# All causal masks as TensorE products of 64 rows, in a hybrid attention block on eight cores

### What does this kernel compute?

```python
for start in range(0, s_len, Q_BLOCK):           # Q_BLOCK = 128
    z = einsum('bqhd,bkhd->bhqk', qb, kb) * dh ** -0.5
    mask = s_idx[None, :] < t_idx[:, None]       # strictly causal
    log_fail = where(mask, log_sigmoid(-z), 0.0)
    after = cumsum(log_fail, axis=3, reverse=True) - log_fail
    a = where(mask, exp(log_sigmoid(z) + after), 0.0)
    outs.append(einsum('bhqk,bkhd->bqhd', a, vb))
# around it: RMSNorm, input projection, pooling mixer, output projection,
# MLP with squared relu, gated per-layer embedding
```

### What does the change do?

The `mask` items of VectorE and their data (MK, 1024 numbers per partition) are gone. The mask products now stand ahead of the scores of every first step, and use 64 rows instead of 32; rows 32 to 63 are zeros. The product that closes a sequence reads all 128 rows instead of rows 96 to 127. The one row VE, which lay in row 0 of LV, gets a place of its own, since row 0 of LV is now read and must stay zero.

```diff
@@ make_plan @@
             elif kind in ("val", "score", "sig", "loc", "e"):
-                if kind == "loc" and part == 0 and STEPS[k][2] == 0 and STEPS[k][0] in MASKED_LATER:
-                    plan.items += [("mask", k, 0), ("mask", k, 1)]
                 plan.items.append((kind, k, part))
@@ build_program @@
-        VE = LV
+        VE = MS[:, 6936:7448].bitcast(F16)
...
-        MK = MS[:, 6936:7960].bitcast(F16).rearrange("p (j t) -> p j t", j=8)
...
             load_xt(1)
-            e0.dma_start(out=MK, in_=masks.rearrange("p (j t) -> p j t", j=8)).then_inc(d_msk, 16)
             for hh in range(2):
-                e0.dma_start(out=MKA[32 * hh:32 * hh + 32, :], in_=maskmm[:, 0:128]).then_inc(d_mmk, 16)
-                e0.dma_start(out=MS[32 * hh:32 * hh + 32, 8960:9856], in_=maskmm[:, 128:1024]).then_inc(d_mmk, 16)
+                e0.dma_start(out=MKA[64 * hh:64 * hh + 64, :], in_=maskmm[:, 0:128]).then_inc(d_mmk, 16)
+                e0.dma_start(out=MS[64 * hh:64 * hh + 64, 8960:9856], in_=maskmm[:, 128:1024]).then_inc(d_mmk, 16)
@@ tensor_program, score @@
-                    add = t == 0 and s not in MASKED_LATER
+                    add = t == 0
                     if add:
                         e.wait_ge(d_mmk, 64)
                         for hh in range(2):
-                            rows = slice(32 * hh, 32 * hh + 32)
+                            rows = slice(64 * hh, 64 * hh + 64)
                             e0.matmul(z[:, hh * 512:(hh + 1) * 512].rearrange("p (j b t) -> p j b t", j=2, b=2),
                                       lhsT=MKA[rows, :], rhs=MKB[rows, :, :, (3 - a) * 32:(3 - a) * 32 + 128],
                                       start=True, stop=False)
@@ tensor_program, val, last part of a sequence @@
                         for hh in range(2):
                             lo, hi = hh * 64, hh * 64 + 64
-                            e0.matmul(OB[lo:hi, :], lhsT=LV[96:128, pr * 128 + lo:pr * 128 + hi],
-                                      rhs=F[k % 3][96:128, 8, hh * 256:(hh + 1) * 256], start=False, stop=False)
+                            e0.matmul(OB[lo:hi, :], lhsT=LV[:, pr * 128 + lo:pr * 128 + hi],
+                                      rhs=F[k % 3][:, 8, hh * 256:(hh + 1) * 256], start=False, stop=False)
@@ scalar_program, vrow_out @@
                     e.wait_ge(s_fix, 6 - s)
-                    wait_out(e, "vlast", 7)
                     e0.activation(out=VE[0:1, :], in_=bank[0:1, :], func=AF.Copy).then_inc(out_sem, 1)
@@ vector_program @@
-                elif kind == "mask":
-                    _, k, b = item
-                    e.wait_ge(s_f, 4 * k + 4)
...
-                    e0.tensor_tensor(out=own, in0=own,
-                                     in1=MK[64 * b:64 * b + 16].unsqueeze(2).to_broadcast([16, 8, 2, 128]),
-                                     op=ALU.max).then_inc(s_mask, 1)
                 elif kind == "loc":
...
                         e.wait_ge(s_f, 4 * k + 2)
-                        if STEPS[k][2] == 0 and STEPS[k][0] in MASKED_LATER:
-                            e.wait_ge(s_mask, masks_up_to(k))
@@ _mask_products @@
-    a = np.zeros((32, 128), np.float32)
-    b = np.zeros((32, 2, 2, 7, 16, 2), np.float32)
+    a = np.zeros((64, 128), np.float32)
+    b = np.zeros((64, 2, 2, 7, 16, 2), np.float32)
```

More of the change, by code:

```diff
@@ L56, in last_step @@
     return max(k for k in range(NS) if sequence(k) == q)
-MASKED_LATER = (7, 6)
-def masks_up_to(k):
-    return sum(2 for i in range(k + 1) if STEPS[i][2] == 0 and STEPS[i][0] in MASKED_LATER)
 def totals_before(k):
@@ L421, in build_program @@
     steps = din("steps", [128, 384])
-    masks = din("masks", [128, 1024])
-    maskmm = din("maskmm", [32, 1024])
+    maskmm = din("maskmm", [64, 1024])
     ident32 = din("ident32", [128, 128])
@@ L558, in build_program @@
         d_csf = sem("d_csf")
-        d_msk = sem("d_msk")
         d_mmk = sem("d_mmk")
@@ L601, in build_program @@
         s_f = sem("s_f")
-        s_mask = sem("s_mask")
         s_loc = sem("s_loc")
@@ L1589, in vector_program @@
                                      op=ALU.mult).then_inc(t_ev, 1)
-                elif kind == "mask":
-                    _, k, b = item
-                    e.wait_ge(s_f, 4 * k + 4)
-                    if k == 0:
-                        e.wait_ge(d_msk, 16)
-                    own = F[k % 3][64 * b:64 * b + 16, 1:9, :].rearrange("p j (h b t) -> p j h b t", h=2, b=2)[:, :, :, b, :]
-                    e0.tensor_tensor(out=own, in0=own,
-                                     in1=MK[64 * b:64 * b + 16].unsqueeze(2).to_broadcast([16, 8, 2, 128]),
-                                     op=ALU.max).then_inc(s_mask, 1)
                 elif kind == "loc":
@@ L1783, in _mask_products @@
                             b[16 * blk + u, par, blk, d, q, two] = 1.0
-    return np.concatenate([a, b.reshape(32, 896)], axis=1)
+    return np.concatenate([a, b.reshape(64, 896)], axis=1)
 def _mixers(g):
@@ L1831, in _prepare @@
         "steps": _steps(),
-        "masks": _masks(),
         "maskmm": _mask_products(),
```

### What did one profiled run look like?

How to read it: one execution, slowest core, us unless ns; L and a number is a source line. 1 busy time by engine, 2 the same in 40 slices (tenths; PEclk the granted TensorE clock), 3 DMA queues, 4 the chain that set the end, 5 groups by cost and what they waited for, 6 DMA issues and landing times.

```text
span 1779.3 us, 40516 instructions; the slowest of 8 cores (1764.9 to 1779.3 us)
## 1 busy us (share of the span) xinstructions
PE 1549.5 (87%) x14344; PEld 843.7 (47%) x14344; DVE 1185.0 (67%) x1949; ACT 1019.0 (57%) x1447; POOL 355.9 (20%) x526
## 2 busy tenths in 40 slices
PE   2798889998899898988869878799999999999996
PEld 0443444443343343434324334466666666666663
DVE  1357888889999989999978868434434443443443
ACT  1366677877878877878768868233333233323331
POOL 2111222331332323333231221210100000010000
PEclk9899999999999989999989989699999999999998
DMA  9773423455253325232364344452222222222220
GB/s 204 204 150 76 94 58 75 99 85 87 74 81 68 86 38 87 45 56 39 70 99 103 76 129 146 115 147 68 79 70 76 98 80 70 68 80 69 80 73 36
DMA packets 94467, 157.40 MB, mean 88 GB/s; under 512 B 22528, under 2 KB 64064, under 8 KB 92224
## 3 DMA queue, kind: packets, MB, share of 16 engines
q1 hardware_dynamic: 72624, 109.71, 20.1%
q0 software_dynamic: 21648, 45.10, 16.9%
HBM read 187.26 MB, written 29.39 MB: 122 GB/s over the span
## 4 chain that ended last, share of the span: by engine, by line
PE 60%; DVE 10%; ACT 9%; issue 9%; POOL 4%; DMA 4%; SPq 3%; DVEq 0%; ACTq 0%; POOLq 0%
PE BG L1247 10%; PE Z L1261 10%; PE PX L1220 6%; PE Z L1155 6%; PE BG L1006 5%; PE BG L1019 4%; ACT FT L1436 4%; PE PX L1285 3%; PE PX L976 3%; DVE MS L1633 2%; DVE XT L1669 2%; PE PX L1179 2%; ACT FT L1470 2%; DMA yscr<-XT 2%; PE PX L1185 2%
## 5 line engine op out<-in xcount | busy, mean ns | idle before, releaser
L1436 ACT ACTIVATE FT<-Z 128x1024 f16<-128x1024 f32 x576 | 569.3, 1028 | 148.6 <-PE PX L1220 81.1
L1491 ACT ACTIVATE MS<-BG 128x512 f32<-128x512 f32 x128 | 76.4, 597 | 337.0 <-PE BG L1247 336.8
L1220 PE MATMUL PX<-FT,BIG 128*64 128x256 f16 x2304 | 245.2, 297 | 17.5 <-DVE FT L1648 7.1
L1247 PEld LDWEIGHTS BG<-MS,BIG 128*128 128x128 bf16 x4096 | 241.9, 98 | 31.2 <-issue 1.5
L1247 PE MATMUL BG<-MS,BIG 128*128 128x128 bf16 x4096 | 252.0, 220 | 1.1 <-DVE MS L1573 1.1
L891 POOL COPY MS<-MS 128x4 f16<-128x4 f16 x112 | 128.2, 1145 | 569.1 <-DVE MS L1633 569.0
L1155 PE MATMUL Z<-MS,BIG 64*128 64x256 bf16 x2304 | 214.5, 282 | 25.3 <-ACT FT L1436 24.5
L1633 DVE TENSOR_TENSOR_SCAN MS<-PX,MS 128x520 f16<-128x520 f16 x144 | 177.8, 1234 | 66.4 <-PE PX L1179 64.4
L1706 DVE TENSOR_TENSOR FT<-MS 128x512 bf16<-128x512 f32 x64 | 44.3, 692 | 217.8 <-ACT MS L1491 217.8
L1220 PEld LDWEIGHTS PX<-FT,BIG 128*64 128x64 f16 x2304 | 111.9, 112 | 150.1 <-issue 129.2
L1155 PEld LDWEIGHTS Z<-MS,BIG 64*128 64x128 bf16 x2304 | 77.4, 95 | 159.1 <-issue 151.3
(11 more groups left out here) (161 smaller groups left out, 2207.1 us busy)
## 6 DMA issues: line engine op xcount, KB each, us to landing
BIG<-xkp SPq DMA_DIRECT2D x64, 512.0 KB, 4.6
FT<-g_post SPq DMA_DIRECT2D x47, 512.0 KB, 3.9
XT<-xtp POOLq DMA_DIRECT2D x20, 512.0 KB, 7.7
wuscr<-w_up POOLq DMA_DIRECT2D x32, 256.0 KB, 4.9
wdscr<-w_down POOLq DMA_DIRECT2D x32, 256.0 KB, 4.1
BIG<-wuscr SPq DMA_DIRECT2D x2, 4096.0 KB, 17.1
BIG<-wdscr SPq DMA_DIRECT2D x2, 4096.0 KB, 19.4
BIG<-w_in SPq DMA_DIRECT2D x24, 256.0 KB, 11.6
```

The lines of the kernel that those rows point to most:

```text
L1220: inst = e0.matmul(OB[lo:hi, :], lhsT=FVP[pr][:, at + lo:at + hi], rhs=F[k % 3][:, slot, hh * 256:(hh + 1) * 256], start=(t == 0 and part ...
L1247: inst = e0.matmul(BG[r % 2][:, i * 128:(i + 1) * 128], lhsT=WUP[:, kc, (4 * q + i) * 128:(4 * q + i + 1) * 128], rhs=hnT[b % 2][:, kc, :] ...
L1436: e0.activation(out=F[k % 3][:, 1 + 2 * a:3 + 2 * a, :].rearrange("p j (h t) -> p j h t", h=2), in_=Z[n % 2][:, :].rearrange("p (h j t) -> ...
```

### What were the times without the change?

| | before |
|---|---|
| time, median of 3 runs | 1791.09 us (1778.05 to 1799.35) |
| the profiled execution's own time | 1780.79 us |
| its span | 1779.3 us |
| busy, whole span: TensorE, VectorE, ScalarE | 1549.5, 1185.0, 1019.0 us |
| busy from 120 to 230 us: TensorE, VectorE, ScalarE | 93.58, 93.34, 71.36 us |
| busy from 420 to 1100 us: TensorE, VectorE, ScalarE | 584.35, 613.17, 541.24 us |
| products of line 1148 (32 rows) | 192 |
| products of line 1214 (closing a sequence) | 64 |
| chain of waits: TensorE, VectorE, ScalarE, issue | 60%, 10%, 9%, 9% |

### What was predicted before the run?

Either TensorE or VectorE could end waits in the first two blocks; VectorE was fuller later. 6 us from tile shape, 4.7 us of masks less up to 7 us of partly hidden products, and 1 us loading gave about 9 us: 1782 us, range 1767 to 1797.

### Did it help?

Change in run time: -0.98%.

The changed kernel took 1760.65 us (median of 4 runs, 1759.87 to 1762.83); the kernel before took 1784.57 us with a fourth run beside its first three (1773.05 to 1799.35). The ratio is 0.9902, with a 95% interval of 0.9879 to 0.9925: 17.5 us less, 0.98%. In some executions the cores of one die get a lower clock and take some per cent longer; ratios, their intervals and the differences in us given with them leave such runs out, so they need not agree with a median over all runs (here the two medians lie 23.9 us apart).

A forecast was written before the change was run, and what follows sets the result against it.

The forecast's parts named there:

- The offset at a change of tile shape: Mask pairs ahead of scores in another tile shape pay 0.09 to 0.10 us once per group; 64 rows remove it.
- How many changes: In the mask products ahead of the scores, 192 old pairs give back 0.1 us each, 19 us of TensorE.
- What share of it reaches the end: In the blocks where VectorE is fuller, about a third of TensorE's 19 us reaches the end, 6 us.
- The VectorE masks, 4.7 us, from their pieces in the chain of waits: First two blocks: sixteen VectorE masks removed, 19.4 us in all, of which about 4.7 us are on the path.
- The new products, up to 7 us on the path, partly hidden: First two blocks: 32 new pairs of mask products on TensorE cost 0.22 us each, up to 7 us, partly hidden.
- The closing product, 3 us of TensorE: At a sequence's end, the closing product gets its neighbours' shape and saves 32 times 0.1 us, 3 us of TensorE.
- 1 us of loading: A gain of 1 us from loading, counted in the sum of about 9 us.
- The way in which it could have ended slower: 64 rows remove no offset; 32 new pairs at 0.32 us lie fully on the first two blocks' path, 10 us: 1801 us.

### Why was the prediction half right: direction and parts?

The prediction gave 9 us less, 1782 us in a range from 1767 to 1797. The gain was 17.5 us, or 14.6 us when it was run again, and the time of 1760.65 us lies under the range. Part of that is the starting value: the prediction counted from 1791.09 us, the median of three runs of the kernel before, which with a fourth was 1784.57 us and on the two chips of the experiments 1779.28 and 1780.97 us. As a share of the starting value the range reached from 1.3% less to 0.3% more, and the measured 0.98% less lies in it, just inside the "within 1%" that the prediction gave the most weight. The rest is the size of the terms: the forecast had the direction and the parts, but half to two thirds of the gain.

**The main cause of the outcome** is two causes of like size. The VectorE masks of the first two blocks are gone: without any mask there, these blocks took 115.2 us instead of 124.7 us, 9.5 us less, of which the new TensorE products take back 2.3 us (medians over the cores, one profile each; this comparison also holds the small edits of the change, which were not varied alone). And mask products of 64 rows have the tile shape of the scores behind them: that alone, in the kernel before, took 5.7 us off the time (ratio 0.9968, 0.9956 to 0.9981); by the profile all of it lies in the six later blocks, where VectorE never masked anything.

Point by point:

- *The offset at a change of tile shape.* The prediction read about 0.1 us per change from starts in the timeline and forecast that 64 rows remove it. It held: 0.32 us to the scores became 0.22 us, came back as 0.32 us when the rows were put back to 32, and was gone with 64 rows alone. The Trainium skill's page "TensorEngine Tiling (Array Packing)", in its section "Key Properties", says that a change of the tiling mode, not of the tile alone, drains TensorE. This case's traces agree in that each change of shape costs about 0.10 us from start to start; they have no row for the drain itself.
- *How many changes.* This step was wrong. It took the 192 mask products of the kernel before for 192 pairs and got 19 us. They are 96 pairs. It also missed the change between scores and the next mask pair, once per first step. Right is 24 first steps times 5 changes times 0.10 us, 12 us.
- *What share of it reaches the end.* "About a third", for VectorE was thought to be the fuller engine, gave 6 us. With 64 rows alone 5.7 us were measured by the kernels' times, and 8.7 us by the times of the scans that open and close the six blocks: half to three quarters of 12 us. (Putting all masks back to 32 rows, 160 changes or 16 us, cost 10 us.) The near hit of 6 us is thus two errors that cancel: too many changes, too small a share. VectorE was indeed busier there (613 of 680 us against 584), but in the kernel before TensorE holds 53 to 55% of the chain of waits in these six blocks, on every core, and VectorE 12 to 13%. (The 60% that the prediction had for TensorE is for the whole span, with the part behind the last step.)
- *The VectorE masks, 4.7 us, from their pieces in the chain of waits.* Mis-sized: with all masks of the first two blocks left out, 9.5 us were measured. The chain from 116 to 230 us had 4.1% of 114 us, 4.7 us, on core 5 too. The next paragraphs look for what it leaves out.
- *The new products, up to 7 us on the path, partly hidden.* The working left open how much is hidden; the forecast of 9 us comes out of its other terms (6, 4.7 and 1 us) only with 2.7 us for them. Leaving them out brought 2.3 us of the 7 us, so the size was right and the step to it missing. In the changed kernel the chain of waits gives them 5.3% of the 114 us from 116 to 230 us, 6 us, so the chain would have priced them far too high.
- *The closing product, 3 us of TensorE.* It is in the trace (0.22 to 0.14 us, 32 times), and with it put back to 32 rows the ratio to the kernel before was 0.9911, against 0.9918 for the changed kernel on another chip: nothing that can be measured. The sum of the prediction had no term for it at the end.
- *1 us of loading.* Not shown: VectorE's first scan came at 115.4 and 116.6 us in two profiles of the changed kernel, and at 116.7 us before.
- *The way in which it could have ended slower*, 64 rows without an effect and the new pairs fully on the path, had both halves refuted: the offset went, and the pairs cost 2.3 of 7 us.

Chain of waits by line, 116 to 230 us, the changed kernel, core 5:

```profile
by line: PE BG L1005 18.1%; PE BG L992 10.4%; PE PX L1206 9.2%; issue 8.1%; DMA yscr<-MS 6.9%; PE Z L1141 6.8%; PE Z L1134 5.3%; PE BG L1019 4.9%; PE BG L1114 3.0%; PE PX L1165 3.0%; PE PX L1171 2.2%; ACT BIG L1293 2.0%; PE BG L978 2.0%; PO
```

What did the masks cost beside their own time in the chain? The same stretch of the same core, before and then changed: busy us (instructions) of each engine, granted TensorE clock, DMA share, GB/s.

```profile
120.00:230.00 110.00, 93.17 (x768) 43.88 (x766) 94.23 (x160) 71.63 (x120) 25.09 (x38) 0.97 0.40 88
```

```profile
120.00:230.00 110.00, 98.97 (x863) 47.42 (x861) 81.05 (x148) 76.67 (x127) 24.09 (x40) 1.00 0.41 91
```

In the same 110 us VectorE went from 94 to 81 us, TensorE did 95 products more (54 of them new mask products), and its granted clock rose from 0.97 to 1.00. One such place in the kernel before, core 5, TensorE's timeline (idle time before a group, and who ended it, in brackets), and under it the windows before and within the drop of the clock:

```profile
144.79 0.61 PE L1006 MATMUL BG<-WIN,XT 128*128 128x512 bf16 x2
147.15 0.19 PE L1118 MATMUL BG<-CST,MS 128*128 128x2 bf16 x2 [1.75 <-ACT MS L1409]
147.72 1.02 PE L1006 MATMUL BG<-WIN,XT 128*128 128x512 bf16 x4 [0.39 <-ACT BIG L1334]
148.68 0.30 PE L1220 MATMUL PX<-FT,BIG 128*64 128x256 f16 x2
148.91 1.89 PE L1006 MATMUL BG<-WIN,XT 128*128 128x512 bf16 x4
```

```profile
145.00:149.00 4.00, 1.86 (x11) 0.66 (x10) 3.94 (x9) 2.42 (x5) 0.97 (x2) 0.98 0.02 2
149.00:152.00 3.00, 3.00 (x14) 0.99 (x16) 0.59 (x2) 1.08 (x2) 1.41 (x2) 0.50 0.00 0
```

TensorE had work for 1.86 of 4 us, and VectorE was full (3.94 us). Then the granted clock fell to the lower level, 1.2 GHz, and four products that had taken 1.02 us took 1.89 us. It was not VectorE, though, that the wait of 1.75 us ended on. The chain of waits there (the same core; start us, us, what) runs over a store of 4.66 us, set off behind a VectorE instruction that started at 141.28 us; ScalarE (line 1409) waited for it to land before it made what TensorE's next product reads, and the masks, which ran from 141.69 to 144.14 us, are not in it:

```profile
141.84 4.66 DMA yscr<-MS
```

In the changed kernel the same place, core 5:

```profile
144.96 0.61 PE L992 MATMUL BG<-WIN,XT 128*128 128x512 bf16 x2
145.75 0.19 PE L1104 MATMUL BG<-CST,MS 128*128 128x2 bf16 x2 [0.18 <-ACT MS L1394]
146.50 1.02 PE L992 MATMUL BG<-WIN,XT 128*128 128x512 bf16 x4 [0.56 <-ACT BIG L1320]
147.46 0.30 PE L1206 MATMUL PX<-FT,BIG 128*64 128x256 f16 x2
147.69 1.04 PE L992 MATMUL BG<-WIN,XT 128*128 128x512 bf16 x4
```

The idle time is 0.18 and 0.56 us instead of 1.75 and 0.39 us, and the second group of four keeps its 1.04 us. The drop goes with the wait at this place rather than with the masks as such: in the kernel before, the six cores that waited 1.24 to 3.33 us here had it and the two that waited 0.42 and 0.89 us had not; with no masks in the first two blocks two cores still waited 2.04 and 2.53 us and had it, and the six that waited 0.50 to 1.55 us had not. In the second profile of the changed kernel core 6, whose store took 5.32 us, waited 2.08 us and had it too. Why the store mostly landed sooner without the VectorE masks is not shown.

Over all cores the first two blocks before had 7.7 us at the lower clock on average, which takes at most half of that, 3.9 us, from TensorE; without the masks on VectorE it was 0.0 to 1.3 us. With the 4.7 us of the chain that makes 8.6 of the 9.5 us. That sum is argued and not shown by a run that holds the clock fixed: how much of the 9.5 us is the clock, and how much waiting, stays open, since on average over the cores both shrink and grow together (24.3 us at the lower clock, and 16.9 us more time, with the masks doubled).

### What carries over to other kernels?

Small products that stand between products of another tile shape cost a fixed time per change of shape, here 0.10 us; fill them with zero rows up to the neighbour's shape, since here the added rows cost no time (0.22 us from the pair to its scores with 64 rows, 0.32 us with 32), and count the changes on both sides from the program's order, not the products. Read their price from start to start of the groups, as the durations of the products don't show it.

The share of a group in the chain of waits is no price in either direction: masks with 4.7 us in it were worth 9.5 us, and products with 6 us in it cost 2.3 us. Where two engines are both 85% busy, leave the group out or double it to get its price. The two need not agree: here doubling cost 16.9 us where leaving out gave 9.5 us.

### What did the runs show of the hardware that was not expected?

A product of 64 rows and 512 columns takes no longer than one of 32 rows (median 386 against 385 ns); the pair of the closing product with 128 rows side by side takes 0.14 us to the next group, where 32 rows took 0.22 us. And a wait of 1.75 us of TensorE, in a stretch where it was busy for 1.86 of 4 us, was followed by 3.4 us at the lower clock. In the kernel before six of eight cores had such a drop of 3.4 or 6.8 us that began between 146 and 150 us. In the changed kernel, with waits of 0.28 us or less at that place, no core had one between 100 and 240 us in one profile, and in the other a single core had one, at 151.6 us, behind a wait of 2.08 us. What ended the wait was the landing of a small store, 4.66 us after its issue on one core and 5.32 us on another.
